# Five x tiles instead of two for the k-hat-times-x stage, and the sample units moved ahead of it

**Profile.** One profiled execution on the slowest core, in us unless ns is written; L12 is line 12 of the kernel. 1 busy time (PEld: TensorE's weight loads), 2 busy tenths in 40 slices (PEclk: granted clock), 3 DMA queues, 4 the chain that ended last, 5 costly groups with the idle time before them and its releaser, 6 DMA issues.

```text
span 2339.7 us, 36255 instructions; the slowest of 8 cores (2314.7 to 2339.7 us)
## 1 busy us (share of the span) xinstructions
PE 2132.8 (91%) x13631; PEld 1290.7 (55%) x13631; DVE 808.3 (35%) x1302; ACT 488.2 (21%) x871; POOL 298.1 (13%) x360
## 2 busy tenths in 40 slices
PE   4899899998999599984887999999999999999998
PEld 1354444443446244553665666666666666666666
DVE  1122234244566233233334222424242323233336
ACT  2212220132333000243443122020101010101014
POOL 0000001100003111133445450000000000000000
PEclk8999999999999799986898999999999999999999
DMA  8886445834743967315331638162626262534303
GB/s 206 217 184 174 134 146 107 150 59 108 160 113 57 160 110 158 73 54 159 112 106 37 153 102 144 37 113 41 118 43 118 38 110 47 98 59 86 73 19 147
DMA packets 102954, 253.36 MB, mean 108 GB/s; under 512 B 42241, under 2 KB 50321, under 8 KB 94578
## 3 DMA queue, kind: packets, MB, share of 16 engines
q0 software_dynamic: 28752, 136.39, 34.0%
q1 hardware_dynamic: 72944, 114.15, 15.4%
q10 hardware_dynamic: 1090, 0.52, 0.1%
HBM read 348.78 MB, written 38.63 MB: 166 GB/s over the span
## 4 chain that ended last, share of the span: by engine, by line
PE 81%; DMA 9%; DVE 3%; issue 2%; ACT 2%; POOL 1%; SPq 0%; DVEq 0%; ACTq 0%; POOLq 0%
PE ps L994 19%; PE ps L1018 19%; PE ps L595 13%; PE ps L603 11%; PE ps L961 5%; PE ps L902 3%; DMA xc_n<-xT 3%; DMA xt_x<-xr 2%; DMA xc_n<-xo 2%; PE ps L740 2%; PE ps L716 1%; PE ps L832 1%; DMA gla_s<-Sout_v 1%; PE ps L752 1%; PE ps L713 1%
## 5 line engine op out<-in xcount | busy, mean ns | idle before, releaser
L1018 PE MATMUL ps<-HT_m,wd_m 128*128 128x348 bf16 (+3 forms) x3072 | 453.7, 310 | 0.3 <-ACT HT_m L1263 0.3
L994 PE MATMUL ps<-A_n,wu_m 128*128 128x348 bf16 (+1 forms) x3072 | 452.8, 310 | 0.0
L994 PEld LDWEIGHTS ps<-A_n,wu_m 128*128 128x128 bf16 x3072 | 300.4, 98 | 151.2 <-issue 0.2
L1018 PEld LDWEIGHTS ps<-HT_m,wd_m 128*128 128x128 bf16 x3072 | 300.0, 98 | 151.5 <-issue 0.6
L1635 DVE TENSOR_TENSOR x1T_o<-x1T_o,ps 128x348 f32<-128x348 f32 (+3 forms) x384 | 196.2, 516 | 238.3 <-PE ps L1018 238.3
L595 PE MATMUL ps<-A_n,Wt_n 128*128 128x348 bf16 (+2 forms) x1536 | 272.3, 335 | 1.8 <-ACT gv_g L1195 1.0
L1263 ACT ACTIVATE HT_m<-rl_o 128x348 bf16<-128x348 f32 (+1 forms) x192 | 94.4, 492 | 751.5 <-DVE rl_o L1615 751.5
L603 PE MATMUL ps<-Wt_n,A_n 128*128 128x512 bf16 (+1 forms) x1056 | 238.5, 383 | 7.7 <-ACT kout_t L1109 7.2
L1615 DVE SCALAR_TENSOR_TENSOR rl_o<-ps,rBo_n 128x348 f32<-128x348 f32 (+1 forms) x192 | 99.8, 520 | 353.8 <-PE ps L994 353.8
L595 PEld LDWEIGHTS ps<-A_n,Wt_n 128*128 128x128 bf16 x1536 | 151.2, 100 | 109.9 <-issue 9.2
L603 PEld LDWEIGHTS ps<-Wt_n,A_n 128*128 128x128 bf16 (+1 forms) x1056 | 101.8, 98 | 133.2 <-issue 18.0
(11 more groups left out here) (212 smaller groups left out, 1819.5 us busy)
## 6 DMA issues: line engine op xcount, KB each, us to landing
wu_m<-wu_flat POOLq DMA_DIRECT2D x16, 2048.0 KB, 14.4
wd_m<-w_down POOLq DMA_DIRECT2D x16, 2048.0 KB, 23.6
Wt_n<-wflat POOLq DMA_DIRECT2D x28, 1024.0 KB, 15.5
xc_n<-xT SPq DMA_DIRECT2D x48, 512.0 KB, 5.7
xt_x<-xr POOLq DMA_DIRECT2D x16, 768.0 KB, 8.0
Kt_u<-ck POOLq DMA_DIRECT2D x36, 256.0 KB, 5.9
Vt_u<-cv POOLq DMA_DIRECT2D x36, 256.0 KB, 7.3
xc_n<-xo SPq DMA_DIRECT2D x16, 520.0 KB, 6.0
```

What stands on the lines that cost most here:

```text
L994: ins = e.o.matmul(ps[:, 0:n], lhsT=ub[:, kc, fc * 128:(fc + 1) * 128], rhs=A[:, kc, c0:c0 + n], start=kc == 0, stop=kc == 15)
L1018: ins = e.o.matmul(ps[:, 0:n], lhsT=wd[g % 2][:, fc, dc * 128:(dc + 1) * 128], rhs=HT[g % 2][:, fc, c0:c0 + n], start=f8 == 0, stop=f8 == 7)
```

**Timings so far.**

| | us |
|---|---|
| median of 3 runs | 2337.45 |
| lowest, highest | 2335.55, 2338.65 |
| profiled execution | 2341.72 |
| its span, core 2, the slowest | 2339.7 |
| spans of the 8 cores | 2314.7 to 2339.7 |
| TensorE busy, of the span | 2132.8 |
| mean granted TensorE clock, core 2 | 0.956 |
| VectorE, ScalarE, GpSimd busy | 808.3, 488.2, 298.1 |

**Task.**

```python
proj = rmsnorm(x, attn_norm_w) @ w_in            # split into GLA q, k, v, gates and attention q, k, v
# GLA: S_t = diag(a_t) S_{t-1} + k_t^T v_t ; o_t = q_t S_t
# sample attention: each of 16 query tokens reads 129 cached rows at stride 1, 4 and 16
kg = jnp.take(k_all, idx_c, axis=1).reshape(B, T, J, H, E)
vg = jnp.take(v_all, idx_c, axis=1).reshape(B, T, J, H, E)
s = jnp.einsum('bthe,btjhe->bhtj', q, kg)
...
x = x + jnp.concatenate([gla_part, att_part], axis=-1) @ w_out
return x + jnp.square(jax.nn.relu(rmsnorm(x, ffn_norm_w) @ w_up)) @ w_down
```

**Change tried.** The x tiles get a ring of five buffers. Two stay where they were; the third lies over the space of the GLA state (`Sf`, `Sb`), the fourth and fifth over the space of the cached sample keys and values and the broadcast queries. So the sample units must all be through before the fourth and fifth tile are loaded: they are paced over `two` alone. The load of tile 2 is issued at the start of the own GLA keys, tiles 3 and 4 at the end of `two`, between the two last weight loads (`wl` 10 and `wl` 11). In the stage the tile for `M` f+5 is loaded once `M` f is done. The first loads of the sample tokens' GLA state (`S0` buffers), which share space with tiles 3 and 4, and the clearing of `khat4` wait for the end of the stage.

```diff
         two += k + q
+    two[-24].append(("ml", 2))
     two[-3].append(("wl", 10))
-    two[-1].append(("wl", 11))
+    st += [("ring", 5)] + weave(two, (prep(1), 0, 0.7), (prep(0), 64, 0.62), (sample_ticks(), 5, (len(two) - 8) / 55))
+    st += [("ml", 3), ("ml", 4), ("wl", 11)]
     m = [[("M", f)] for f in range(16)]
-    for f in range(14):
-        m[f].append(("ml", f + 2))
+    for f in range(11):
+        m[f].append(("ml", f + 5))
...
     mv += vo[1]
-    two += mv
-    st += [("ring", 5)] + weave(two, (prep(1), 0, 0.7), (prep(0), 64, 0.62), (sample_ticks(), 5, (len(two) - 12) / 53))
+    st += [x for u in mv for x in u]
...
+    SF_START = X2.off
...
     xt = Arena(nc, XC_START, "x").alloc("xt", [128, 24, 128], BF16, 2)
+    xt.append(Arena(nc, SF_START, "y").alloc("xt2", [128, 24, 128], BF16))
+    xt += Arena(nc, AT_START + 16640, "z").alloc("xt3", [128, 24, 128], BF16, 2)
...
-            e.wait_ge(*S[f"d_xt{f % 2}"].at(f))
+            e.wait_ge(*S[f"d_xt{f % 5}"].at(f))
             for t in range(24):
-                ins = e.o.matmul(ps[:, :], lhsT=xt[f % 2][:, t, :], rhs=kh[:, t, :], start=t == 0, stop=t == 23)
+                ins = e.o.matmul(ps[:, :], lhsT=xt[f % 5][:, t, :], rhs=kh[:, t, :], start=t == 0, stop=t == 23)
...
         else:
-            e.wait_ge(*S["full"].at("sv", len(UNITS) - 1))
-            e.wait_ge(*S["prod"].at(len(UNITS) - 1))
+            e.wait_ge(*S["full"].at("M", 15))
...
+            elif f == 2:
+                e.wait_ge(*S["khT"].at(0, 3, 1))
+                e.wait_ge(*S["full"].at("gk", 0, 3, 1))
+            elif f < 5:
+                e.wait_ge(*S["full"].at("sv", len(UNITS) - 1))
+                e.wait_ge(*S["prod"].at(len(UNITS) - 1))
             else:
-                e.wait_ge(*S["full"].at("M", f - 2))
-            e.o.dma_start(out=xt[f % 2][:].rearrange("p a b -> p (a b)"), in_=xr_d[f]).then_inc(*S[f"d_xt{f % 2}"].hit(f))
+                e.wait_ge(*S["full"].at("M", f - 5))
+            e.o.dma_start(out=xt[f % 5][:].rearrange("p a b -> p (a b)"), in_=xr_d[f]).then_inc(*S[f"d_xt{f % 5}"].hit(f))
...
-        elif kind == "sf3":
-            e.wait_ge(*S["full"].at("sv", len(UNITS) - 1))
+        elif kind == "Sf":
+            e.wait_ge(*S["full"].at("M", 15))
             e.wait_ge(*S["prod"].at(len(UNITS) - 1))
             sp_s0(e, 0)
-        elif kind == "Sf":
-            e.wait_ge(*S["full"].at("M", 15))
```

More of the change, by code:

```diff
@@ L1845, in gpsimd_program @@
         pool_mlp(e)
-        loads_done(e, ["d_wgl", "d_w0a", "d_w0b", "d_w1a", "d_w1b", "d_xt0", "d_xt1", "d_Kt0", "d_Kt1", "d_Vt0", "d_Vt1",
+        loads_done(e, ["d_wgl", "d_w0a", "d_w0b", "d_w1a", "d_w1b", "d_xt0", "d_xt1", "d_xt2", "d_xt3", "d_xt4", "d_Kt0", "d_Kt1", "d_Vt0", "d_Vt1",
                        "d_wo0", "d_wo1", "d_wo2", "d_wu0", "d_wu1", "d_wd0", "d_wd1"])
```

**Estimate beforehand.** TensorE was taken to set the time where the change acts, idle only at the k-hat-times-x stage's entry; 25 + 3 - 8 = 20 us saved gave 2317.5 us, between 2305 and 2332.

**After the run.** New time over old: 1.0127, so slower.

The changed kernel took 2365.7 us as the median of four runs (2357.98 to 2388.08), against 2336.83 us before. The ratio is 1.0127 with a 95% interval of 1.0095 to 1.0158: it is slower by some 29 us in these runs, where 20 us less had been forecast. Timed again beside the last experiments it came to 2361.02 us and a ratio of 1.009 (1.0061 to 1.0119), a loss of some 21 us.

What follows compares the result with a forecast made beforehand.

Steps and rivals of the forecast that it cites:

- one of order in a full queue: Entry of the k-hat-times-x stage: TensorE waits 29.7 us for x tiles, the third queued behind two pairs of weight loads.
- loading tiles ahead of the second weight would save 25 us of it: Entry of the k-hat-times-x stage: tiles 3 and 4 land near 781 and 787, about when wanted; 25 us saved.
- tile 5: In the stage, x tile behind the second weight: lands near 808, wanted at 798; 5 us taken from up to 10.
- 3 us of slow clock would go with the gap: Stage matmuls after the long gap ran at 6.62 us instead of 5.34; without the gap, 3 us more saved.
- moving the sample matmuls costs nothing in itself: Sample matmuls moved out of the stage: they cost the same elsewhere.
- the wait of the value matmuls for their exponentials would grow by about 8 us: Sample units every 6.6 us, keys issued every 10 us before, over weight loads in one queue: 3.8 us wait grows 8.
- The strongest way to the other side: Projections: keys held up, 8 us at each of four weight loads, tile 5 10 us: 2350 us; slower by over 0.2%: 0.07.

**Why the prediction was wrong.**

**The main cause.** In the mean of the cores the kernel became 19 us longer: 52.9 us more in the projections, 29.9 us less in the k-hat-times-x stage, 4 us less in the other parts. The change makes room for three more x tiles by pushing all 48 units of sample attention into the projections, and there the value matmuls wait for their exponentials. With the denser pace put in alone, and the x tiles left as they were, the kernel took 2374.74 us (ratio 1.0129, interval 1.0107 to 1.015) and the projections 545.3 us instead of 493.3, as in the changed kernel (546.2): the whole loss of 53 us is the pace's.

**Point by point.** That the wait for x tiles at the entry of the stage (28.1 us in the mean of the cores) is one of order in a full queue, and that loading tiles ahead of the second weight would save 25 us of it: right in kind. It fell to 4.8 us, by 23.3. But 9.5 of the 23.3 us came not from the order: with the pace alone the wait was already down to 18.6 us, as the sample loads had left the queue. That the size came out near 25 us is partly luck. So is the agreement at tile 5, for which 5 us had been taken from between 0 and 10, and which cost 4.8 us: four cores waited 7 us and four 2 to 3. The reckoning behind it was good: tile 5 was to land 48 us after the first of the two weights was issued and to be wanted after 38 us, and on core 0 it landed after 44 us and was wanted after 37.

That 3 us of slow clock would go with the gap: right in kind. TensorE's busy time in the stage fell by 5.6 us in the mean, about 4 of it products that were moved out, so that some 2 us are the clock's.

That moving the sample matmuls costs nothing in itself: right, 15 units are some 4 us of TensorE's time in either place.

That the wait of the value matmuls for their exponentials would grow by about 8 us: **this is the step that failed.** It grew by 31 us, from 4.3 to 35.1 us. TensorE's idle time in the projections grew by 35.2 us, and its busy time by 17.8 us, of which about 4 us are the moved products and about 14 us what matmuls lost at the lower clock. That makes the 52.9 us. The 8 us were put down to one cause, keys that land late behind weight loads, without a sum, beside a wait of 3.8 us before. But those 3.8 us were what was left over after a slack of 10 us between a unit's product on VectorE and its value matmuls, and say nothing of how large the hidden delays were: on core 0 VectorE had waited 36.5 us for keys and its scans of the GLA gates 50.9 us for ScalarE already before, and TensorE 2.2 us for exponentials in the same projections. The change cut this slack to under 7 us, and to 4.6 us among the own keys and queries, and two kinds of delay came out. With the reloads of keys and values left out, the projections became 20.0 us shorter; with the value matmuls freed of the exponentials, 19.4 us; with both, 39.4 us. So late loads cost about 20 us. The other 20 us are waits for exponentials that stay when no load is late. By VectorE's timeline most of these units stand in its list behind scans of the GLA gates, and the scans wait for ScalarE, mostly for 2 to 5 us and once for 10; no run moved the scans to show their part by itself. The prediction did not look at what stands between the units in VectorE's list.

The clock was left out on this side of the sum, too. On core 0 eleven waits for exponentials, from 0.6 to 10.7 us, cost more than their own length: the granted clock fell from 0.98 to 0.94 in the projections. As it stands at one of two levels, 2.4 and 1.2 GHz, this means some 65 us at the lower one instead of some 25. The matmuls after a wait show it. In TensorE's timeline after, core 0, two units of projection matmuls took 7.07 us, and the next two, right after a wait of 3.28 us, 8.75 us, with a granted clock of 0.63 over the first 4.5 us:

```profile
505.36 7.07 PE L607 MATMUL ps<-Wt_n,hxB_p 128*128 128x512 bf16 x32
515.71 0.34 PE L657 MATMUL ps<-p_c,Vt_u 128*128 128x1 bf16 x8 [3.28 <-ACT p_c L1147]
...
515.97 8.75 PE L599 MATMUL ps<-hxB_p,Wt_n 128*128 128x512 bf16 x32
```

The Trainium skill ("TensorE: Matmul & The Clock Gate", section "What's actually happening") has it that the throttled clock is the default and activity releases it. The trace agrees in that the slow matmuls of this line stand right behind a wait.

The strongest way to the other side had been named: keys held up at four weight loads, 8 us each, and 10 us back at tile 5, with 2350 us. It had the right sign and the right place and one of the two causes. That cause came out smaller than named, about 20 us and not 32, and on core 0 it stopped the value matmuls in one long piece only, 10.7 us behind the first weight load. What it lacked was the other 20 us and the slow matmuls.

**What stays open.** With the reloads left out and the value matmuls freed, the projections still took 13.5 us more than before. About 4 us are the moved products; the idle time is 5.8 us and the busy time at the lower clock some 4 us above before. TensorE then waits 5 to 8 us (cores 3 and 0) for VectorE's work on the own keys and queries, for which neither core waited before. Nor was the part of the scans measured by a run of its own, and the gain of the five tiles is clear in the profiles (15 us of the stage) but not in the timed runs.

**What to carry to other kernels.**

A wait that the profile shows as small may be a large delay minus a slack. Before the pace of interleaved work is raised, take from the timeline how long each unit's chain really takes at its worst places (behind weight loads, behind operations that wait for another engine), and compare that with the new distance between producer and consumer in the lists, not with the wait of before.

Buffers are paid for by moving other work. Price the place where that work goes as carefully as the gap that it closes, and count every new stop of TensorE with the slow matmuls behind it: here 35 us of idle time brought about 14 us of lost clock.

**What the runs showed of the hardware.**

The two causes added up almost exactly (19.4 and 20.0 us alone, 39.4 us together), although both run through the same in-order list of VectorE. The same program on eight cores fell apart into two groups in one execution: four cores (0, 3, 4 and 7) reached the stage 548 to 553 us after the transposes of the sample keys and waited 7 us for tile 5, the other four (1, 2, 5 and 6) needed 541 to 544 us and waited 2 to 3 us. The kernel before splits in the same way, into other groups: cores 1, 2, 4 and 7 had spans of 2334 to 2340 us, the other four 2315 to 2323 us. The measured time goes by the slower group, and the slower groups lie 22 us apart, the means of all cores 19 us. So the grouping explains little of the 29 us by which the first timed runs differ; these spread over 30 us, and the repeated runs gave 21 us. Why the cores part is not shown.
